# Hybrid attention and RWKV-7 encoder layer on 8 cores: half of the 64x64 turns in the recurrence done in TensorE's transpose mode

### What is the reference?

```python
def rwkv7_scan(r, decay, k, v, a_vec, b_vec, reverse):
    def step(S, inp):
        r_t, w_t, k_t, v_t, a_t, b_t = inp
        sa = jnp.einsum('bhvk,bhk->bhv', S, a_t)
        S = S * w_t[:, :, None, :] + sa[..., None] * b_t[:, :, None, :] + v_t[..., None] * k_t[:, :, None, :]
        return S, jnp.einsum('bhvk,bhk->bhv', S, r_t)
    _, ys = lax.scan(step, s0, xs, reverse=reverse)
...
    for d, rev in enumerate((False, True)):
        y = y + rwkv7_scan(hs(r), hs(decay[:, :, d]), hs(k_dir[:, :, d]), hs(v), -kk, kk * hs(a[:, :, d]), rev)
```

### What does the change do?

A helper `turn_halves` takes over the turns of 64x64 tiles in two places: where Z is turned to give X at the start of each round, and where X is turned to give Z at the end of each level. Before, both tiles of a pair were plain float32 matmuls with the tile as the stationary operand and a 64x64 block of the identity as the moving one. Now the tile in partitions 0 to 63 is a `transpose` with the same operands, and the tile in partitions 64 to 127 stays a matmul. Order, waits and buffers stay.

```diff
+                def turn_halves(out, tile):
+                    lower, upper = half(0), half(1)
+                    pe.transpose(out(lower), tile(lower), id_s[lower, lower])
+                    return pe.matmul(out(upper), tile(upper), id_s[upper, upper], start=True, stop=True)
+
                 def turn(r, what):
...
                         for d in D2:
                             for h in range(2):
-                                for q in map(half, R2):
-                                    mm = pe.matmul(FR[0][q, half(2 * d + h)], Zd[r % SZ][q, d, half(h)], id_s[q, q], start=True, stop=True)
+                                mm = turn_halves(lambda q: FR[0][q, half(2 * d + h)], lambda q: Zd[r % SZ][q, d, half(h)])
...
                                 for h in range(2):
-                                    for q in map(half, R2):
-                                        mm = pe.matmul(bank[q, half(4 + h)], xs(h)[q, :], id_s[q, q], start=True, stop=True)
+                                    mm = turn_halves(lambda q: bank[q, half(4 + h)], lambda q: xs(h)[q, :])
```

### What did one profiled run look like?

How to read it: one execution, slowest core, us unless ns; L and a number is a source line. 1 busy time by engine, 2 the same in 40 slices (tenths; PEclk the granted TensorE clock), 3 DMA queues, 4 the chain that set the end, 5 groups by cost and what they waited for, 6 DMA issues and landing times. The chain is left out here.

```text
span 894.8 us, 20650 instructions; the slowest of 8 cores (885.1 to 894.8 us)
## 1 busy us (share of the span) xinstructions
PE 806.6 (90%) x8582; PEld 728.8 (81%) x8582; DVE 525.9 (59%) x1005; ACT 396.0 (44%) x768; POOL 196.8 (22%) x394
## 2 busy tenths in 40 slices
PE   4899997999958899899999888999897999999995
PEld 3799997998836455687788777889896999999994
DVE  5934466567775415877644342566777866666443
ACT  4422433344353143566544244665454644444441
POOL 4411122112350061655545532000002000000001
PEclk9999998899967999999999798999998999999998
DMA  7522514153230020222031133236463565666541
GB/s 157 133 78 77 192 48 148 53 151 123 95 110 1 26 66 24 67 68 67 20 71 35 22 88 103 73 99 191 138 191 114 164 176 181 187 188 183 183 154 48
DMA packets 58392, 95.94 MB, mean 107 GB/s; under 512 B 27542, under 2 KB 34422, under 8 KB 58172
## 3 DMA queue, kind: packets, MB, share of 16 engines
q1 hardware_dynamic: 57916, 93.56, 35.1%
q0 software_dynamic: 384, 1.07, 0.5%
HBM read 81.35 MB, written 12.47 MB: 105 GB/s over the span
## 5 line engine op out<-in xcount | busy, mean ns | idle before, releaser
L87 PE MATMUL pr_u_ps<-pr_h_hi,pr_whi 128*128 128x258 f32 x456 | 136.4, 299 | 6.9 <-DVE pr_wlo L1243 5.3
L87 PE MATMUL fi_b<-en_h_hi,en_whi 128*128 128x256 f32 x448 | 129.4, 289 | 6.5 <-DVE en_h_lo L2679 5.5
L87 PE MATMUL pr_u_ps<-pr_h_hi,pr_wlo 128*128 128x258 f32 x456 | 131.5, 288 | 0.0
L87 PE MATMUL pr_u_ps<-pr_h_lo,pr_whi 128*128 128x258 f32 x456 | 131.4, 288 | 0.0
L197 DVE TENSOR_TENSOR en_wlo<-spare,en_whi 128x1024 fp32r<-128x1024 f32 (+1 forms) x100 | 119.4, 1198 | 16.5 <-ACT en_whi L192 13.4
L87 PE MATMUL fi_b<-en_h_hi,en_wlo 128*128 128x256 f32 x448 | 127.8, 285 | 0.0
L87 PE MATMUL fi_b<-en_h_lo,en_whi 128*128 128x256 f32 x448 | 127.7, 285 | 0.0
L192 ACT ACTIVATE en_whi<-spare 128x1024 fp32r<-128x1024 f32 (+1 forms) x100 | 103.0, 1031 | 23.1 <-PE fi_b L87 23.0
L87 PEld LDWEIGHTS pr_u_ps<-pr_h_hi,pr_whi 128*128 128x128 f32 x456 | 89.3, 196 | 9.6 <-DVE pr_wlo L1243 3.8
L87 PEld LDWEIGHTS fi_b<-en_h_hi,en_whi 128*128 128x128 f32 x448 | 86.8, 194 | 7.7 <-issue 6.9
L87 PEld LDWEIGHTS pr_u_ps<-pr_h_hi,pr_wlo 128*128 128x128 f32 x456 | 89.3, 196 | 0.7 <-issue 0.5
(11 more groups left out here) (348 smaller groups left out, 1878.7 us busy)
## 6 DMA issues: line engine op xcount, KB each, us to landing
spare<-w_rest SPq DMA_DIRECT2D x92, 512.0 KB, 3.9
pr_w<-w_in SPq DMA_DIRECT2D x21, 512.0 KB, 4.5
uT<-branches SPq DMA_DIRECT2D x9, 512.0 KB, 3.0
pp_work<-xT SPq DMA_DIRECT2D x16, 258.0 KB, 4.1
blocks_a<-rf_abk SPq DMA_DIRECT2D x12, 256.0 KB, 2.1
spare<-w_rest SPq DMA_DIRECT2D x8, 384.0 KB, 3.7
blocks_a<-rw_abk SPq DMA_DIRECT2D x8, 256.0 KB, 2.5
rf_abk<-uT SPq DMA_DIRECT2D x13, 128.0 KB, 2.4
```

The lines of the kernel that those rows point to most:

```text
L87: mm = pe.matmul(out, w[a](k), x[b](k), start=start and k == 0 and part == 0, stop=stop and k == kt - 1 and part == 2)
```

### How fast was the old version?

| | |
|---|---|
| time, median of 3 runs | 902.93 us (902.03 to 903.04) |
| time of the profiled execution | 896.91 us |
| its span on the slowest core | 894.8 us (the 8 cores: 885.1 to 894.8) |
| PE busy (matmul) | 806.6 us, 90% of the span, 8582 instructions |
| PEld busy (weight load) | 728.8 us, 81% |
| DVE, ACT, POOL busy | 525.9, 396.0, 196.8 us |
| granted TensorE clock, mean per core | 0.952 to 0.963 |

### Did it help?

New time over old: 1.124, so slower.

With the change the kernel takes 1012.9 us (median of 5 runs), before it 902.93 us; the ratio is 1.124, with a 95% interval of 1.117 to 1.130. Four of the five runs took 1008.4 to 1015.0 us; in the fifth the cores of one half of the chip had a lower clock than the others, and it took 1068.4 us.

What follows compares the result with a forecast made beforehand. TensorE was taken to bound the recurrence, busy for 199.57 of 222 us. With pairs staying at about 120 ns the gain was about 0, at best a us or two: 902.5 us, range 896 to 915 us.

Steps and rivals of the forecast that it cites:

- one matmul record of each pair goes, and nothing else moves: Turns of 64x64 tiles: one record fewer in each of 240 pairs, 240 in all, nothing from the other engines.
- the two halves of the array go on running side by side when one of them is in transpose mode: Turn pairs: lower half does one record and idles, upper needs 2 x 58 ns; pair stays about 120 ns, gain about 0.
- 30 ns a record: Batch of 32 turns: 1.15 us less the last one's 0.22 us gives 30 ns a record, 120 ns a pair.
- The way to the other side: Turn pairs: transpose may not run beside plain matmul; 174 ns a pair, about 12 us more, 915 us; slower had chance 0.35.
- the clock stays where it was: TensorE in the recurrence: its clock was read as 0.96, and no change of it was forecast.
- the rival: Turn pairs: transpose not beside plain matmul, 58 + 116 = 174 ns a pair, 915 us; slower had chance 0.35.

### Why was the prediction wrong?

The main cause: TensorE lets its array run empty whenever its form changes, that is how many rows and columns of it an instruction uses, and the float32 transpose of a 64x64 tile behaves as another form than the plain 64x64 matmul beside it. The change made 240 pairs alternate between the two, two changes of form a pair. A pair went from about 118 ns to 427 ns, 240 x 309 ns = 74 us at full clock, and the granted clock in the stage fell from 0.96 to 0.80. Together that made the recurrence 107 us longer (mean of the cores) and the kernel 110 us. That the change of form is enough by itself was shown without a transpose: with the lower tile turned by a plain matmul over all 128 partitions and the upper one by the plain 64x64 matmul the kernel took 1021.6 us, and with both turned over 128 partitions 897.2 us, the time of the kernel before.

Point by point:

- **That one matmul record of each pair goes, and nothing else moves:** right. The records fell from 8582 to 8342, by 240, and the busy time of VectorE stayed at 525 us.
- **That the two halves of the array go on running side by side when one of them is in transpose mode, so that a pair stays at about 120 ns:** this step failed. The overlap seen before was between records of one form. Its 30 ns a record were a mean: the starts lie 7 and 52 ns apart by turns, two tiles side by side. With the forms mixed they lie 171, 107 and 149 ns apart. Even the two records of the upper matmul start 107 ns apart instead of 58: the weight load of the first one after a change starts only 2 ns ahead of its matmul, where it is 54 to 56 ns otherwise.
- **The way to the other side, a pair of 174 ns because transposes and matmuls take turns, for 915 us:** the direction was right and the size was far off. It counted the streams laid end to end, 58 + 116 ns, and nothing for emptying and refilling, which make up the other 253 of the 427 ns.
- **That the clock stays where it was:** the prediction read 0.96 off the trace before and had no term for a change of it. In the changed kernel 137 of the recurrence's 325 us ran at the lower level, 1.2 GHz, against 7 of 218 us before. What that cost is an estimate. At the lower level a pair takes 644 ns (242, 160 and 242 ns between the starts) instead of 427, so a stretch full of such pairs loses a third of its time to it, and other work at most half: between 44 and 65 us for the additional 130 us. The recurrence grew by 107 us and TensorE's idle time in it fell by 14 us, from 23 to 9 us (means of the cores), so 121 us of work came in, near 74 + 44.
- **The range:** its upper end of 915 us was the price of the rival, so it held neither the emptying nor the clock.

The trace before had what was needed, in the hand-overs between lines instead of in the turns. (In a form such as 128*64 the first number is the rows of the array in use and the second its columns.) There a plain 64x64 turn starts 152 ns after a 128*64 record, 202 ns after a 128*128 one and 306 ns after a 64*128 one of 256 columns, where it starts 30 ns on average after another 64x64 record. One such hand-over, a group of 64*64 records between 128*128 products (start, length, line, count):

```profile
570.66 0.28 PE L87 MATMUL rw_FR<-en_h_hi,en_wlo 128*128 128x256 f32 x1
570.78 0.28 PE L87 MATMUL rw_FR<-en_h_lo,en_whi 128*128 128x256 f32 x1
570.99 0.46 PE L2391 MATMUL rw_SN<-rw_u,rf_abk 64*64 64x64 f32 x8
571.38 0.39 PE L87 MATMUL rw_FR<-en_h_hi,en_whi 128*128 128x256 f32 x1
571.60 0.28 PE L87 MATMUL rw_FR<-en_h_hi,en_wlo 128*128 128x256 f32 x1
```

Products of one form start 0.12 us apart. To the 64*64 group it is 0.21 us, and after it the first product needs 0.22 us until the second may start, with a length of 0.39 instead of 0.28 us. What was missing was to ask whether the transpose shares its neighbour's form.

The Trainium skill, page "TensorEngine Tiling (Array Packing)", section "Key Properties", has the rule: "Changing tiling mode (not just tile) drains the TensorE". The traces agree, with 148 ns from a 64-column record to the next form against 30 ns on average without a change. The same page of the Trainium skill, section "Restrictions", says that column tiling disables transpose mode for float32 inputs. That fits what the hand-overs show: after a 64*128 record, which has the full width of columns, the transpose starts 209 ns after the last start, where a plain 64x64 turn needs 306 ns. It is the only form of plain matmul seen here after which the transpose doesn't pay. That it really occupies 64 rows and all the columns is thus inferred from this one kind of hand-over, and was not tried by itself.

Two more runs bear out the cost per change. With two or four transposes together and the matmuls behind them, a transpose starts 56 to 82 ns after another one, and the kernel took 929.3 us, 33 us above the 896.7 us of the kernel before in the same series, instead of 110. It did not come out ahead: a transpose and a matmul still never overlap, and a pair takes 300 ns in the levels. With the change in the turn of Z to X alone, 80 pairs, the kernel took 936.8 us, 40 us more.

What lowers the clock is shown only in part. It falls in the runs in which the turns empty the array over and over, and why it does so is not shown. With plain matmuls in two forms 122 us of the recurrence ran at the lower level, so transposes are not needed for it. With the same 240 transposes in the grouped order, at half of the direct cost (37 against 74 us), it was only 25 us, so that time follows neither the count of transposes nor the direct cost in proportion. The Trainium skill, page "TensorE: Matmul & The Clock Gate", section "Part 4: PE-mode transpose", says that transposes don't count as busy in the same way. No run here isolates that, and the run of two plain forms shows that it isn't needed for the fall.

### What carries over to other kernels?

Before mixing two kinds of TensorE instruction, look up in the trace what the hand-over between their forms costs, and multiply it by the number of hand-overs, two for each pair that alternates: here about 150 ns each, against 30 ns a record, so that leaving out 240 records cost 110 us. Small matmuls in the quarters of the array are cheap because they overlap; keep them in one form, in long runs, and if another form is needed, group it. An instruction's shape in the profile isn't proof of its form: compare the start of the next one behind each kind of neighbour.

### What was not expected of the hardware?

- TensorE's array runs empty at each change of form, float32 transposes and plain matmuls alike: the next start comes 148 to 173 ns after a record of 64 columns, against 56 to 59 ns for one of the same form in the same part of the array, and 202 ns after a 128*128 one of 128 columns, against 109 ns.
- The first matmul after a change shows its weight load in full: the load starts 2 ns ahead of it instead of 54 to 56 ns, and its two records start 107 ns apart instead of 58.
- A stage in which TensorE counts as 97% busy can have the lower clock for 42% of its time (137 of 325 us), where the same stage at 90% busy had it for 3% (7 of 218 us): the busy share counts the gaps of emptying as work, as a record is shown for 216 to 267 ns and the next one starts 148 to 173 ns after it.
- At the lower level a pair of transpose and matmul takes 644 ns instead of 427, one and a half times as long and not twice.
